# Reordering the front of an eight-core decoder layer: second x part before the first weight tile, two token tiles per v0 weight tile, attention's products behind the filler's halo rounds

## The chip, the cores and the metric

The kernel runs on the 8 cores of one Trainium2 chip. Every core gets its own window of tokens and computes without talking to the others. The time is device microseconds of the slowest core; the three timed runs of the kernel before took 364.54, 364.80 and 365.17 us.

## What is computed

The reference is one decoder layer over 512 tokens of width 1024, in float32 (cut to what matters here):

```python
h = rmsnorm(x, norm_pre_mix)
p = h @ w_in                                   # 1024 x 8192
xa, ga, q, fz, vi, og, gate_a, gate_b = jnp.split(p, split_idx, axis=-1)
ya = rg_lru(causal_dwconv(xa, ...), ...) * gelu(ga)
ob = hgrn2(q, fz, vi, lb_all[l])               # gated linear attention, 8 heads
yb = head_rmsnorm(ob) * silu(og)
mix = sigmoid(gate_a) * (ya @ w_branch_a) + sigmoid(gate_b) * (yb @ w_branch_b)
x = x + rmsnorm(mix @ w_out, norm_post_mix)
u_gate, u_val = jnp.split(causal_dwconv(rmsnorm(x, norm_pre_ffn) @ w_up, ...), 2, axis=-1)
x = x + rmsnorm((gelu(u_gate) * u_val) @ w_down, norm_post_ffn)
```

## The kernel before

Each core owns 64 output tokens. It reads a window of 512 tokens that ends at its own ones, because both mixers carry state along the sequence; what only the own tokens need (q, ga, og, the gates, the branches, the feed-forward part) is computed for these 64 and two halo tokens. Everything is written out by hand: one function for each engine, run in the order of its text, with semaphores between them.

**Weights.** All big weights come as tiles of 128x2048 floats (1 MB) through a ring of 7 buffers, `w_raw`, to which free memory is added later. SyncE (SP) issues the loads in the order of `LOAD`. For products that reach over all 512 tokens, a tile is split in two parts, `w_hi` (rounded) and `w_lo` (the rest), and a product is three matmuls: hi by hi, hi by the activations' lo part, lo by hi. ScalarE (ACT) makes `w_hi` by a copy (`split_hi`, L594) and VectorE (DVE) makes `w_lo` by a subtraction (`split_lo`, L876). Products for the own tokens alone use `w_raw` as it is.

**The front.** `x` arrives in four parts of 128 tokens (`window(t)` on SP, L483). For each part, ACT makes the root mean square (`x_rms`, L604 to L608), DVE scales it into `h_tm` (`h_scale`, L929), TensorE (PE) turns it by eight transposes (`turn`, L1225), ACT copies the rounded part out of PSUM (`turn_hi`, L613) and DVE makes the rest (`turn_lo`, L936). The scaling needs the gain row, which PE spreads over the partitions (L1238). `keep_warm` (L1232) issues matmuls of the identity by itself, whose results nobody reads.

**v0** is the first product: values for heads 0 to 3, all 512 tokens. It has two weight tiles, v0a (input channels 0 to 511) and v0b (the others). `v_product` goes token tile by token tile: for each of the four, 8 hi matmuls (L1248, L1249) and 4 lo matmuls (L1253) with v0a, then the same with v0b, and between the two the turning of the next part of x. The first tile's `w_hi` is made by DVE (L946), the second's by ACT. ACT moves each finished token tile to `v_tm` (`v_tile`, L632), which frees its PSUM bank for the tile after the next one. Then comes `own_whole("q")`.

**The heads.** For head j, PE computes the forget gate's product (`over_tokens`, L1356, L1357, L1360), the gates and outputs of head j-1, the xa product, turns the keys, and then fills with products for the own tokens, named in `SLOTS[j]`: `own_rounds` (L1264, four matmuls of 32 columns each side by side in the array, for 64 own tokens) and `halo_rounds` (L1274, for the halo). `attend(j)` holds two products of attention: keys by values (L1429, eight matmuls) and keys by queries (L1432). In heads 1, 2, 5 and 6 (`own_product`) it stands between own and halo rounds, in heads 0 and 4 (`own_whole`) between the own rounds of the two halves, in head 3 inside v1 after its second token tile. In head 7 it is written out apart, behind the own rounds of the first branch half. Behind `attend(j)` on DVE is `state(j)`, which copies both results to SBUF for `outputs(j)`, called in the next head. The halo rounds signal `tile_done`, for which SP waits before it loads into the same buffers.

The first of these orders is set by a few lines of the PE function:

```python
            turn(0)
            keep_warm(5, 5)
            ...
            v_product(0, None)
            pe.wait_ge(h_own_ready, 2)
            own_whole("q", ("v0.2", "v0.3"))
```

Of the kernel before, what the change touches and what calls it, by code (L numbers as in the profile page):

```python
# [8 lines left out]
ALU = mybir.AluOpType  # L9
# [143 lines left out]
def layer(nc, x, mask_in, wts, par, lru, gains, out):  # L153
    ctx = ExitStack()
    with ctx:
# [165 lines left out]
        lo_ready = sem("lo_ready")  # L321
        tile_done = sem("tile_done")
# [141 lines left out]
        def _(sp):  # L464
# [21 lines left out]
            sp.dma_start(g_row[:, :], gains[G_PRE:G_PRE + 1, :]).then_inc(g_pre_landed, 16)  # L486
            tile(LOAD[0])
            window(1)
# [96 lines left out]
        def _(act):  # L585
# [30 lines left out]
            x_rms(0)  # L616
            turn_hi(0)
            x_rms(1)

            act.wait_ge(hi_ready, 1)  # L620
            split_hi(TILE["v0b"])
            turn_hi(1)
# [85 lines left out]
            act.wait_ge(h_scaled, 2 * 2)  # L708
            v_tile(0, 0)
            turn_hi(2)  # L710
# [160 lines left out]
        def _(dve):  # L871
# [72 lines left out]
            turn_lo(0, [0])  # L944
            dve.wait_ge(w_landed[RAW_SLOT[0]], 16)
            V.tensor_scalar(w_hi[0][:, :], w_raw[RAW_SLOT[0]][:, :], 1.0, None, ALU.mult).then_inc(hi_ready, 1)  # L946
            split_lo(TILE["v0a"])
            turn_lo(0, [1])
            h_scale(1)
            split_lo(TILE["v0b"])  # L950
            turn_lo(1)
# [258 lines left out]
        def _(pe):  # L1210
# [30 lines left out]
            keep_warm(5, 5)  # L1241
# [71 lines left out]
            def v_product(g, prior, after=None):  # L1313

                tiles = [TILE[f"v{g}a"], TILE[f"v{g}b"]]
                for t in range(NT):
                    psum = bank[B_OWN + t % 2][:, :]
                    if t >= 2:
                        pe.wait_ge(own_read, READ[f"v{g}.{t - 2}"])
                    elif prior:  # L1320
                        pe.wait_ge(own_read, READ[prior[t]])

                    toks = slice(P * t, P * t + P)
                    for b, n in enumerate(tiles):
                        pe.wait_ge(h_ready, 2 * t + b + 1)
                        blocks = range(KT * b, KT * b + KT)
                        if t == 0:
                            hi_landed(n)
                        for k in blocks:
                            over_hi(psum, n, h_hi[:, k, toks], h_lo[:, k, toks], k, k == 0)  # L1330
                        if t == 0:
                            lo_landed(n)
                        for k in blocks:
                            ins = over_lo(psum, n, h_hi[:, k, toks], k, k == KD - 1)
                        if b == 0 and t == NT - 1:
                            ins.then_inc(tile_done, 1)
# [366 lines left out]
```

## Time and profile before

| what | value |
|---|---|
| timed runs, median (lowest to highest) | 364.80 us (364.54 to 365.17) |
| the profiled execution's own time | 364.55 us |
| its span, slowest core (core 6) | 362.8 us |
| spans of the eight cores | 361.1 to 362.8 us |
| PE busy (core 6) | 352.9 us, 97% |
| DVE, ACT, POOL busy | 49%, 41%, 12% |
| DMA, mean over the span | 239 GB/s, 86.72 MB |

The span runs from the first to the last instruction of a core; the execution's own time has 1.75 us around it. A start in the profile is given from the span's start. A matmul's end in it is modelled, and matmuls overlap: how long one takes of PE's time is read from one start to the next, not from its duration. A plain float32 matmul shows as two records, so `keep_warm(5, 5)` is one row of x10 and the 16 matmuls of own rounds one of x32; a transpose or a matmul with hi and lo parts shows as one.

### The profile page before, as it was taken

What the parts mean: (1) busy time and instruction counts of PE and PEld (TensorE: products, weight loads), DVE (VectorE), ACT (ScalarE), POOL (GpSimd) and SP (SyncE); (2) the same over time, 40 slices, a digit from 0 to 9 for tenths busy, and PEclk for the clock granted to TensorE, in tenths of its full rate; (3) what the DMA queues carried; (4) which work ended last, traced back from release to release, by engine and by line L of the source; (5) the groups of instructions that cost most, each with busy time, mean ns of one, the idle gap of its engine ahead of it and who ended that gap; (6) DMA issues with size and microseconds to landing.
All of it is one profiled execution on the core that took longest, in us unless ns stands there. A gap on an engine that the chain in (4) does not pass through costs nothing.

```text
span 362.8 us, 7012 instructions; the slowest of 8 cores (361.1 to 362.8 us)
## 1 busy us (share of the span) xinstructions
PE 352.9 (97%) x2917; PEld 212.4 (59%) x2917; DVE 177.1 (49%) x372; ACT 148.4 (41%) x256; POOL 43.5 (12%) x79
## 2 busy tenths in 40 slices
PE   6899999999999999999999999999999999999993
PEld 3778467377585787886485776854434444346331
DVE  1775725306958476047528377464532255333701
ACT  3563521037474671276265573646001432223211
POOL 1001003006041140005004050301000000000000
PEclk9999999999999999999999999999999999999997
DMA  7999869468363605042395727979999999999991
GB/s 205 327 304 288 316 240 314 153 201 264 139 211 116 233 15 217 2 121 126 118 300 181 248 85 231 342 244 315 286 351 349 320 375 338 310 338 323 339 343 34
DMA packets 14056, 86.72 MB, mean 239 GB/s; under 512 B 1719, under 2 KB 2759, under 8 KB 4040
## 3 DMA queue, kind: packets, MB, share of 16 engines
q1 hardware_dynamic: 13474, 86.00, 70.9%
q8 instruction: 23, 0.38, 0.4%
q10 hardware_dynamic: 550, 0.27, 0.3%
q14 instruction: 9, 0.07, 0.1%
HBM read 85.73 MB, written 0.26 MB: 237 GB/s over the span
## 4 chain that ended last, share of the span: by engine, by line
PE 93%; DMA 4%; ACT 1%; DVE 1%; SPq 0%; issue 0%; ACTq 0%
PE bank L1264 25%; PE bank L1274 13%; PE bank L1356 9%; PE bank L1360 8%; PE bank L1357 8%; PE bank L1618 5%; PE bank L1253 4%; DMA w_raw<-weights_dram 4%; PE bank L1248 4%; PE bank L1249 4%; PE bank L1429 3%; PE bank L1406 1%; PE bank L1368 1%; PE bank L1408 1%; PE bank L1407 1%; PE bank L1600 1%
## 5 line engine op out<-in xcount | busy, mean ns | idle before, releaser
L1356 PE MATMUL bank<-h_hi,w_hi 128*128 128x512 f32 x128 | 52.0, 406 | 0.0
L1357 PE MATMUL bank<-h_lo,w_hi 128*128 128x512 f32 x128 | 50.4, 394 | 0.0
L1264 PE MATMUL bank<-w_raw,g_f 128*32 128x512 f32 x320 | 36.3, 594 | 0.0
L1264 PE MATMUL bank<-w_raw,h_own 128*32 128x512 f32 x320 | 36.2, 595 | 0.0
L876 DVE TENSOR_TENSOR w_lo<-w_raw,w_hi 128x2048 fp32r<-128x2048 f32 x12 | 27.4, 2286 | 14.6 <-ACT w_hi L594 14.6
L1360 PE MATMUL bank<-h_hi,w_lo 128*128 128x512 f32 x128 | 32.3, 395 | 0.0
L1356 PEld LDWEIGHTS bank<-h_hi,w_hi 128*128 128x128 f32 x128 | 24.1, 188 | 8.0 <-issue 2.9
L981 DVE TENSOR_SCALAR f_t<-k_t,hc 128x512 f32<-128x512 f32 x8 | 3.9, 487 | 50.5 <-ACT k_t L744 50.5
L567 POOL TENSOR_TENSOR k_t<-k_t,f_t 128x445 f32<-128x445 f32 x8 | 8.3, 1040 | 161.9 <-DVE f_t L986 161.9
L1360 PEld LDWEIGHTS bank<-h_hi,w_lo 128*128 128x128 f32 x128 | 24.1, 188 | 5.7
L1248 PE MATMUL bank<-w_hi,h_hi 128*128 128x512 f32 x64 | 26.4, 412 | 1.0 <-ACT w_hi L594 1.0
L1357 PEld LDWEIGHTS bank<-h_lo,w_hi 128*128 128x128 f32 x128 | 24.1, 188 | 4.9
L1249 PE MATMUL bank<-w_hi,h_lo 128*128 128x512 f32 x64 | 25.7, 401 | 0.0
L1006 DVE SCALAR_TENSOR_TENSOR xc<-bank,pv,xc 128x512 f32<-128x512 f32 (+3 forms) x32 | 23.9, 747 | 3.0 <-PE bank L1360 2.1
L594 ACT ACTIVATE w_hi<-w_raw 128x2048 fp32r<-128x2048 f32 x11 | 21.1, 1916 | 9.6 <-DMA w_raw<-weights_dram 5.0
L1173 DVE TENSOR_SCALAR u_c<-bank,pv 128x64 f32<-128x64 f32 x22 | 6.5, 338 | 33.0 <-ACT u_c L842 33.0
L1264 PEld LDWEIGHTS bank<-w_raw,h_own 128*32 128x32 f32 x320 | 9.5, 109 | 19.6 <-issue 19.1
L1264 PEld LDWEIGHTS bank<-w_raw,g_f 128*32 128x32 f32 x320 | 9.8, 110 | 18.8 <-issue 17.9
L1618 PE MATMUL bank<-w_raw,yf 128*64 128x512 f32 x88 | 19.4, 596 | 0.0
L1274 PE MATMUL bank<-w_raw,h_own 128*32 128x256 f32 x320 | 18.6, 380 | 0.0
L1274 PE MATMUL bank<-w_raw,g_f 128*32 128x256 f32 x320 | 18.2, 379 | 0.0
L1182 DVE SCALAR_TENSOR_TENSOR u_c<-bank,pv,u_c 128x64 f32<-128x64 f32 x88 | 17.8, 275 | 0.0
(222 smaller groups left out, 534.5 us busy)
## 6 DMA issues: line engine op xcount, KB each, us to landing
w_raw<-weights_dram SPq DMA_DIRECT2D x77, 1024.0 KB, 15.0
x_in<-x_dram SPq DMA_DIRECT2D x4, 512.0 KB, 11.9
lru_w<-lru_w_dram SPq DMA_DIRECT2D x1, 1024.0 KB, 21.2
v_own<-v_tm ACTq DMA_DIRECT2D x2, 132.0 KB
valid<-there_dram SPq DMA_DIRECT2D x1, 256.0 KB, 23.4
x_own<-x_dram SPq DMA_DIRECT2D x2, 128.0 KB, 14.3
g_post<-gains_dram SPq DMA_DIRECT2D x2, 128.0 KB, 12.5
g_pref<-gains_dram SPq DMA_DIRECT2D x2, 128.0 KB, 10.7
```

The costliest lines, as they stand in the source:

```text
L594: A(w_hi[PART_SLOT[n]][:, :], w_raw[RAW_SLOT[n]][:, :], ACT.Copy).then_inc(hi_ready, 1)
L876: V.tensor_tensor(w_lo[PART_SLOT[n]][:, :], w_raw[RAW_SLOT[n]][:, :], w_hi[PART_SLOT[n]][:, :].bitcast(F32), ALU.subtract).then_inc(lo_rea ...
L1006: V.scalar_tensor_tensor(out=xc[j % 2][:, step:T], in0=bank[B_XA][:, 0:T - step], scalar=pcol(j, LRU_TAPS - 1 - step), in1=xc[j % 2][:, st ...
L1182: V.scalar_tensor_tensor(out=uc[:, v, :], in0=src[:, t:t + OWN], scalar=col(pv, O_FFN + FPB * (4 * g + v) + t), in1=uc[:, v, :], op0=ALU.m ...
L1248: MM(psum, xh, part_of(w_hi, n, k), start=first, stop=False)
L1249: return MM(psum, xl, part_of(w_hi, n, k), start=False, stop=False)
L1264: ins = MM(acc[Q * q:Q * q + Q, :], x[:, k0 + k, t:t + Q], w_raw[RAW_SLOT[tiles[q // 2]]][:, HALF * k:HALF * k + HALF], start=first and k ...
L1274: ins = MM(acc[Q * q:Q * q + Q, :], x[:, k0 + k, 0:Q], w_raw[RAW_SLOT[tiles[q // 2]]][:, c:c + QUART], start=first and k == 0, stop=last a ...
L1356: MM(psum, part_of(w_hi, k), h_hi[:, k, :], start=k == 0, stop=False)
L1357: MM(psum, part_of(w_hi, k), h_lo[:, k, :], start=False, stop=False)
L1360: ins = MM(psum, part_of(w_lo, k), h_hi[:, k, :], start=False, stop=k == KD - 1)
L1618: ins = MM(bank[2][OWN * b:OWN * b + OWN, :], yf[:, kb, :], w_raw[RAW_SLOT[n]][:, HALF * (2 * b + k):HALF * (2 * b + k) + HALF], start=kb ...
```

## The change

On SP, the second part of x is issued ahead of the first weight tile. On ACT, `x_rms(1)` moves ahead of `turn_hi(0)`, and `turn_hi(1)` ahead of the split of v0b; later `turn_hi(2)` moves ahead of `v_tile(0, 0)`. On DVE, `h_scale(1)` stands between the two halves of `turn_lo(0)`, `w_hi` of v0a is made in two halves with a semaphore of its own for the first, and `turn_lo(1)` comes before the subtraction for v0a. On PE, `turn(1)` follows `turn(0)`, `keep_warm` grows from 5 to 10 products, and v0 takes token tiles 0 and 1 together through v0a and then through v0b (tiles 2 and 3 follow one by one, with the turning of parts 2 and 3 inside). In heads 0, 1, 2, 4, 5 and 6 `attend(j)` is called after the own and the halo rounds. No arithmetic is added or taken out but for five products of `keep_warm`. Buffers, the order of the later loads and the values computed are the same.

```diff
@@ SP
             window(0)
             sp.dma_start(g_row[:, :], gains[G_PRE:G_PRE + 1, :]).then_inc(g_pre_landed, 16)
+            window(1)
             tile(LOAD[0])
-            window(1)
             tile(LOAD[1])
@@ ACT
             x_rms(0)
+            x_rms(1)
             turn_hi(0)
-            x_rms(1)
-
+            turn_hi(1)
             act.wait_ge(hi_ready, 1)
             split_hi(TILE["v0b"])
-            turn_hi(1)
             x_rms(2)
             x_rms(3)
...
             act.wait_ge(h_scaled, 2 * 2)
+            turn_hi(2)
             v_tile(0, 0)
-            turn_hi(2)
             v_tile(0, 1)
@@ DVE
             h_scale(0)
             turn_lo(0, [0])
+            h_scale(1)
+            turn_lo(0, [1])
             dve.wait_ge(w_landed[RAW_SLOT[0]], 16)
-            V.tensor_scalar(w_hi[0][:, :], w_raw[RAW_SLOT[0]][:, :], 1.0, None, ALU.mult).then_inc(hi_ready, 1)
+            for c in (slice(0, WT // 2), slice(WT // 2, WT)):
+                V.tensor_scalar(w_hi[0][:, c], w_raw[RAW_SLOT[0]][:, c], 1.0, None, ALU.mult)\
+                    .then_inc(first_hi if c.start == 0 else hi_ready, 1)
+            turn_lo(1)
+            dve.wait_ge(first_hi, 1)
             split_lo(TILE["v0a"])
-            turn_lo(0, [1])
-            h_scale(1)
             split_lo(TILE["v0b"])
-            turn_lo(1)
             h_scale(2)
@@ PE
             turn(0)
-            keep_warm(5, 5)
+            turn(1)
+            keep_warm(3, 10)
...
+            def v0_product():
+
+                a, b = TILE["v0a"], TILE["v0b"]
+                pe.wait_ge(first_hi, 1)
+                v_hi(0, 0, 0, range(0, KT // 2))
+                hi_landed(a)
+                v_hi(0, 0, 0, range(KT // 2, KT))
+                v_hi(0, 1, 0)
+                lo_landed(a)
+                v_lo(0, 0, 0)
+                v_lo(0, 1, 0)
+                hi_landed(b)
+                v_hi(0, 0, 1)
+                v_hi(0, 1, 1)
+                lo_landed(b)
+                v_lo(0, 0, 1)
+                turn(2)
+                v_lo(0, 1, 1)
+                for t in (2, 3):
+                    pe.wait_ge(own_read, READ[f"v0.{t - 2}"])
+                    v_hi(0, t, 0)
+                    v_hi(0, t, 1)
+                    if t == 2:
+                        turn(3)
+                    v_lo(0, t, 0)
+                    v_lo(0, t, 1)
...
                 if len(SLOTS[j]) == 2:
                     w = SLOTS[j][0][:-1]
-                    own_whole(w, PRIOR[w], between=lambda: attend(j))
+                    own_whole(w, PRIOR[w])
+                    attend(j)
                     continue
-                for i, f in enumerate(SLOTS[j]):
+                for f in SLOTS[j]:
...
-                        own_product(f[:-1], f[-1], PRIOR[f[:-1]], between=None if i else lambda: attend(j))
+                        own_product(f[:-1], f[-1], PRIOR[f[:-1]])
+                        attend(j)
```

`v_hi(g, t, b)` are the 8 hi matmuls of token tile t with weight tile a or b, `v_lo` the 4 lo ones. v1's product (`v1_product`) keeps the order it had.

**What moved on PE at the front.** Before, from the first turning on (h_tm0 and h_tm1 are parts 0 and 1 of x, turned; w_hi0 and w_lo0 are v0a's; banks 2 and 3 collect token tiles 0 and 1):

```order
L1225 MATMUL bank0<-ident_66,h_tm0_92 128x128 x4
L1225 MATMUL bank1<-ident_66,h_tm0_92 128x128 x4
L1232 MATMUL bank5<-ident_66 128x128 x5
L1248 MATMUL bank2<-w_hi0_56,h_hi_74 128x512
...
L1253 MATMUL bank2<-w_lo0_57,h_hi_74 128x512 x4
L1225 MATMUL bank4<-ident_66,h_tm1_93 128x128 x4
L1225 MATMUL bank5<-ident_66,h_tm1_93 128x128 x4
```

Now:

```order
L1228 MATMUL bank0<-ident_66,h_tm0_92 128x128 x4
L1228 MATMUL bank1<-ident_66,h_tm0_92 128x128 x4
L1228 MATMUL bank4<-ident_66,h_tm1_93 128x128 x4
L1228 MATMUL bank5<-ident_66,h_tm1_93 128x128 x4
L1235 MATMUL bank3<-ident_66 128x128 x10
L1252 MATMUL bank2<-w_hi0_56,h_hi_74 128x512
...
L1257 MATMUL bank2<-w_lo0_57,h_hi_74 128x512 x4
L1257 MATMUL bank3<-w_lo0_57,h_hi_74 128x512 x4
```

The eight transposes of part 1 and ten products of `keep_warm` now stand ahead of the first matmul of v0.

**What moved on PE in a head.** Before, the filler of head 1 (L1264 own rounds, L1274 halo rounds, L1429 and L1432 attention, then the next head's gate product):

```order
L1264 MATMUL bank<-w_raw_49,h_own 32x512 x2
L1429 MATMUL bank<-v_tm,kd_tm 64x128 x8
L1432 MATMUL bank<-q_in,k_in 66x66
L1274 MATMUL bank<-w_raw_54,h_own 32x256 x2
...
L1274 MATMUL bank<-w_raw_49,h_own 32x256 x2
L1356 MATMUL bank<-h_hi,w_hi_56 128x512
```

Now:

```order
L1268 MATMUL bank<-w_raw_49,h_own 32x512 x2
L1278 MATMUL bank<-w_raw_54,h_own 32x256 x2
...
L1278 MATMUL bank<-w_raw_49,h_own 32x256 x2
L1467 MATMUL bank<-v_tm,kd_tm 64x128 x8
L1470 MATMUL bank<-q_in,k_in 66x66
L1394 MATMUL bank<-h_hi,w_hi_56 128x512
```

The halo rounds now follow the own rounds directly, and attention's products stand between halo rounds and the next gate product.

**What moved on ACT at the front** (L604 to L608 the root mean squares, L613 the rounded copy of a turned part, L594 the split of a weight tile). Before:

```order
L608 ACTIVATE rs_c<-rs_c 128x1
L613 ACTIVATE h_hi<-bank 128x4x128 x2
L604 ACTIVATE junk,ssq<-x_in 128x1024
L606 ACTIVATE rs_c<-ssq,eps_col 128x1
L608 ACTIVATE rs_c<-rs_c 128x1
L594 ACTIVATE w_hi_58<-w_raw_50 128x2048
L613 ACTIVATE h_hi<-bank 128x4x128 x2
```

Now:

```order
L609 ACTIVATE rs_c<-rs_c 128x1
L605 ACTIVATE junk,ssq<-x_in 128x1024
L607 ACTIVATE rs_c<-ssq,eps_col 128x1
L609 ACTIVATE rs_c<-rs_c 128x1
L614 ACTIVATE h_hi<-bank 128x4x128 x4
L595 ACTIVATE w_hi_58<-w_raw_50 128x2048
```

The second root mean square, with its wait for part 1 of x, now stands ahead of the copies of part 0.

## Rows read from the trace of the kernel before

**Rows 1.** Spans and mean granted clock of cores 2 and 6.
```profile
core 2: 362.5 us, clock 0.995
core 6: 362.8 us, clock 0.995
```
**Rows 2.** PE's waits on core 6 (total us, times, longest), one of four.
```profile
PE bank L1248 <- ACT w_hi L594: 1.0, 1, 1.0
```
**Rows 3.** PE timeline, core 6: start, duration, line, operation.
```profile
8.54 2.03 PE L1225 MATMUL bank<-ident,h_tm 128*128 128x128 f32 x8
10.36 2.34 PE L1232 MATMUL bank<-ident 128*128 128x128 f32 x10
12.36 0.77 PE L1248 MATMUL bank<-w_hi,h_hi 128*128 128x512 f32 x1
...
13.35 0.63 PE L1248 MATMUL bank<-w_hi,h_hi 128*128 128x512 f32 x1
```
**Rows 4.** Chain that ended last, core 6: start, length, what.
```profile
2.45 13.55 DMA w_raw<-weights_dram
...
23.43 0.93 PE bank L1253 x4
24.36 0.87 PE bank L1225 x8
...
40.08 7.00 PE bank L1264 x64
```
**Rows 5.** DVE timeline at the front, core 6.
```profile
10.32 0.69 DVE L936 TENSOR_TENSOR h_lo<-bank,h_hi 128x512 fp32r<-128x512 f32 x1 [0.93 <-ACT h_hi L613]
10.93 1.22 DVE L946 TENSOR_SCALAR w_hi<-w_raw 128x2048 fp32r<-128x2048 f32 x1
12.18 2.29 DVE L876 TENSOR_TENSOR w_lo<-w_raw,w_hi 128x2048 fp32r<-128x2048 f32 x1
...
14.99 1.40 DVE L929 SCALAR_TENSOR_TENSOR h_tm<-x_in,rs_c,bank 128x512 f32<-128x512 f32 x2
```
**Rows 6.** ACT timeline at the front, core 6.
```profile
11.50 1.06 ACT L604 ACTIVATE junk<-x_in 128x1024 f32<-128x1024 f32 x1 [0.29 <-DMA x_in<-x_dram]
...
24.83 1.09 ACT L613 ACTIVATE h_hi<-bank 128x512 fp32r<-128x512 f32 x2 [2.18 <-PE bank L1225]
28.05 0.60 ACT L632 ACTIVATE v_tm<-bank 128x512 f32<-128x512 f32 x1 [2.13 <-PE bank L1253]
```
**Rows 7.** PE timeline, core 1.
```profile
7.69 2.03 PE L1225 MATMUL bank<-ident,h_tm 128*128 128x128 f32 x8
...
11.46 0.48 PE L1248 MATMUL bank<-w_hi,h_hi 128*128 128x512 f32 x1
```
**Rows 8.** PE timeline, core 2: the start of the q product.
```profile
38.94 3.64 PE L1264 MATMUL bank<-w_raw,h_own 128*32 128x512 f32 x32
```
**Rows 9.** PE timeline, core 6, the filler of head 1 and attention inside it.
```profile
89.56 3.64 PE L1264 MATMUL bank<-w_raw,h_own 128*32 128x512 f32 x32
93.14 1.24 PE L1429 MATMUL bank<-v_tm,kd_tm 128*64 128x128 f32 x16
94.31 0.33 PE L1432 MATMUL bank<-q_in,k_in 128*66 128x66 f32 x2
94.57 1.93 PE L1274 MATMUL bank<-w_raw,h_own 128*32 128x256 f32 x32
...
96.43 0.50 PE L1356 MATMUL bank<-h_hi,w_hi 128*128 128x512 f32 x1
```
**Rows 10.** PE timeline, core 6, head 0: own rounds followed by halo rounds.
```profile
67.98 3.64 PE L1264 MATMUL bank<-w_raw,h_own 128*32 128x512 f32 x32
71.44 3.64 PE L1274 MATMUL bank<-w_raw,h_own 128*32 128x256 f32 x64
```
**Rows 11.** PE timeline, core 6, head 3: attention's last product, then v1.
```profile
144.09 0.33 PE L1432 MATMUL bank<-q_in,k_in 128*66 128x66 f32 x2
144.23 0.48 PE L1248 MATMUL bank<-w_hi,h_hi 128*128 128x512 f32 x1
```

More of the change, by code:

```diff
@@ L321, in layer @@
         lo_ready = sem("lo_ready")
+        first_hi = sem("first_hi")
         tile_done = sem("tile_done")
@@ L1311, in own_whole @@
                 halo_rounds(b, h_own, KT, bank[B_HALO][:, halo_acc], False, True).then_inc(tile_done, 2)
-            def v_product(g, prior, after=None):
-                tiles = [TILE[f"v{g}a"], TILE[f"v{g}b"]]
-                for t in range(NT):
[L1317 to L1336, printed above, removed]
-                        if b == 0 and g == 0 and t + 1 < NT:
-                            turn(t + 1)
-                    if t < NT - 1:
-                        ins.then_inc(part_done, 1)
-                    else:
-                        ins.then_inc(tile_done, 1)
-                    if after and t == 1:
-                        after()
@@ new lines, in v_hi, with v_lo @@
+            def v_hi(g, t, b, blocks=range(KT)):
+                n, toks = TILE[f"v{g}" + "ab"[b]], slice(P * t, P * t + P)
+                if g == 0:
+                    pe.wait_ge(h_ready, 2 * t + b + 1)
+                for k in blocks:
+                    kb = KT * b + k
+                    over_hi(bank[B_OWN + t % 2][:, :], n, h_hi[:, kb, toks], h_lo[:, kb, toks], k, kb == 0)
+            def v_lo(g, t, b):
+                n, toks = TILE[f"v{g}" + "ab"[b]], slice(P * t, P * t + P)
+                for k in range(KT):
+                    kb = KT * b + k
+                    ins = over_lo(bank[B_OWN + t % 2][:, :], n, h_hi[:, kb, toks], k, kb == KD - 1)
+                if t == NT - 1:
+                    ins.then_inc(tile_done, 1)
+                elif b == 1:
+                    ins.then_inc(part_done, 1)
@@ new lines, in v1_product @@
+            def v1_product(prior, between):
+                a, b = TILE["v1a"], TILE["v1b"]
+                for t in range(NT):
+                    pe.wait_ge(own_read, READ[f"v1.{t - 2}" if t >= 2 else prior[t]])
+                    if t == 0:
+                        hi_landed(a)
+                    v_hi(1, t, 0)
+                    if t == 0:
+                        lo_landed(a)
+                    v_lo(1, t, 0)
+                    if t == 0:
+                        hi_landed(b)
+                    v_hi(1, t, 1)
+                    if t == 0:
+                        lo_landed(b)
+                    v_lo(1, t, 1)
+                    if t == 1:
+                        between()
@@ L1445, in summed @@
                 MM(o_sum, ones[:, :], o_sq[:, :], start=True, stop=True).then_inc(o_summed, 1)
[L1447 removed]
+            v0_product()
             pe.wait_ge(h_own_ready, 2)
@@ L1466, in _ @@
                     w = SLOTS[j][0][:-1]
-                    own_whole(w, PRIOR[w], between=lambda: attend(j))
+                    own_whole(w, PRIOR[w])
+                    attend(j)
                     continue
-                for i, f in enumerate(SLOTS[j]):
+                for f in SLOTS[j]:
                     if f == "v1":
-                        v_product(1, ("ogT0", "ogT1"), after=lambda: attend(j))
+                        v1_product(("ogT0", "ogT1"), between=lambda: attend(j))
                     else:
-                        own_product(f[:-1], f[-1], PRIOR[f[:-1]], between=None if i else lambda: attend(j))
+                        own_product(f[:-1], f[-1], PRIOR[f[:-1]])
+                        attend(j)
             j = HEADS - 1
```

1 line of the change is left out of this document (removed).

## The prediction

> **What bounds the kernel now.** I read the spans of the cores first, then PE's waits, then the chain that ended last, and then the timelines of the front engine by engine.
>
> The table of the page has PE busy for 97% of core 6's span, and the list of its waits is short: of four entries, the only one behind the start that this change can touch is 1.0 us for the rounded part of the second weight tile [rows 2]. The chain says where that comes from: v0b was issued at 2.45 us and landed at 16.0 [rows 4], ACT split it, and PE stood. From 40.08 us on, the start of the q product [rows 4], PE is the bound nearly without a gap. So two things can move the time: when v0 ends, and what PE itself spends behind that. The rest of the span after v0 is much the same on every core: core 6 starts q at 40.08 and ends at 362.8, so 322.7 us; core 2 starts it at 38.94 and ends at 362.5, so 323.6 [rows 1, 4, 8]. Core 6 was 1.1 us later at q and not made up for it. A microsecond at the front is therefore a microsecond of the time, as far as the slowest core goes.
>
> **The front, part by part.** I work on core 6.
>
> *Arrival.* Before, part 1 of x landed at 11.5 us [rows 6] behind x part 0 and v0a, 2 MB in all. Now 1 MB lies ahead of its end and it must land before v0a did; v0a was there when DVE took it at 10.93 [rows 5]. So part 1 lands between some 5 and 10.9 us; I take 7 to 8. v0a takes the old place of part 1, about 11.5. Both stand in the same queue, so v0b's landing, at 16.0, does not move.
>
> *The turning of part 1.* DVE has `h_lo` of the first half of part 0 done at 10.93 [rows 5], and goes straight to the two scalings, 1.40 us together [rows 5]: the first is done at 11.7, the second at 12.3. ACT has its root mean square (the square is 1.06 us [rows 6], and two small steps follow) done before that if part 1 lands by 8 or 9. PE, done with part 0 at 10.4, waits some 1.3 us. It then turns part 1. The eight transposes of part 0 took 8.54 to 10.36, 1.82 us [rows 3]; so these go from 11.75 to about 13.5.
>
> *keep_warm.* This is the costliest step. Five of its products took 10.36 to 12.36, 2.0 us, at a clock that was still the lower one of its two levels (1.2 GHz): v0's first matmul starts at 12.36 and its third at 13.35 (0.43 us each, and a little more for the first), against 0.93 us for four, 0.23 each, at 2.4 GHz later on [rows 3, 4]. The mean granted clock of 0.995 [rows 1] hides this start. Ten at that rate are 4.0 to 4.2 us. They are over at 13.5 + 4.1 = 17.6. At the higher clock they would be 2.1, over at 15.6. Which of the two? When the clock rose is read on two cores. On core 1 the unbroken run of transposes and products began at 7.69, and the first matmul at 11.46 is already short (0.48 against 0.77 on core 6): the rise came no later than 3.8 us after the start of the run [rows 7, 3]. On core 6 the run began at 8.54, and the matmul at 13.35 is still long: more than 5.2 us after [rows 3]. The change breaks the run by the 1.3 us of waiting. If it counts anew from 11.75, the rise comes between 15.5 and 17 or later, and `keep_warm` ends between 13.5 + 2.0 + 1.1 = 16.6 and 17.6. With eight cores and the slowest one counting, I take 17.6.
>
> Meanwhile the data are there earlier: DVE makes `h_lo`'s second half (0.61, the distance of its first two rows) and the first half of `w_hi`, 0.6, by 13.6, all of `w_hi` by 14.2, `h_lo` of part 1 by 15.5, and the subtraction for v0a, 2.29, by 17.8; v0b's own by 20.3 as before [rows 5]. So v0 waits for none of them: it starts at 17.6 where it started at 12.36, and asks for v0a's lo part 3.7 us later, at 21.3, for v0b's hi part at 23.2 and its lo part at 26.9. The 1.0 us wait is gone, with 5 us to spare for a late v0b.
>
> *v0 itself.* 96 matmuls (4 token tiles by 24) at 0.2325 (four in 0.93 [rows 4]) are 22.3 us, and two turnings of 0.87 [rows 4] 1.7. One new wait: token tile 2 goes to the bank of tile 0, which ACT frees, and ACT now makes the two copies of part 2 first. From the start of turn(2): ACT's first copy starts 0.6 later, the two take 1.09, the move 0.60 [rows 6], so the bank is free at 2.3; PE is back after 0.87 + 0.93 = 1.8. That is 0.5 us of standing. turn(3) has two sets of lo matmuls (1.86) behind it, which cover its copies. Sum: 22.3 + 1.7 + 0.5 = 24.5, and v0 ends at 17.6 + 24.5 = 42.1, against 40.08. **Core 6: +2.0 us.** Core 2 had no such late v0b; its q product goes from 38.94 [rows 8] to about the same 42.1, **+3.2 us**. Before, v0 took 27.7 us on core 6, so the new order itself runs better by 3.2 (one turning outside, no slow start, no wait), but it starts 5.2 later.
>
> *What lies behind on other engines.* SP refills v0a's buffer after its subtraction, some 3.4 us later than now; v0b's is unchanged. SP already waits there in order, and the queue ahead holds several megabytes; I cost it at nothing. Should that cover be missing, the split of P1 would be late, which PE needs only near 75 us.
>
> **Attention behind the halo rounds.** Nothing is added, but PE loses time wherever it goes from one kind of matmul to another. In head 1 the stretch from own rounds to the next gate product is 89.56 to 96.43, 6.87 us [rows 9]. Own rounds that halo rounds follow directly take 3.46 [rows 10], not 3.58; the halo rounds with the step out of them 1.86; keys by values 1.17 [rows 9]; keys by queries, when a wide matmul follows, 0.14 [rows 11] instead of 0.26. Together 6.63: 0.24 us saved. In heads 0 and 4 the same two steps go, from inside the own rounds. Six heads: **-1.5 us** (bounds: 0 if such steps only change places, 0.7 if only the first is saved). DVE's `state` waits 1.9 us longer (about 7 in heads 0 and 4). Behind it on DVE is only the next head's decay, which needs the next gate product, and that ends later than this; `outputs` comes after that product and the gates too. So I cost the delay at nothing. Buffers come free 1.4 us earlier: no gain while PE waits for no weights.
>
> **Sum.** Core 6: 362.8 + 2.0 - 1.5 = 363.3. Core 2: 362.5 + 3.2 - 1.5 = 364.2. Which core is slowest depends on what core 2 has more behind v0, 0.9 us, and I take the middle, 363.8, 1.0 us over the old slowest span. The profiled execution took 364.55, which would be 365.55; the median of the runs is 364.8, 0.25 above it, and I predict **365.8 us**, +0.3%. A difference under 0.2%, 0.7 us, cannot be told from none here.
>
> **The rivals.**
>
> 1. *The clock rises in spite of the pause* (or early in each core's run). `keep_warm` then takes 2.1 us, v0 starts at 15.6 and ends at 40.1. The late v0b costs nothing any more, so core 6 ends at 361.3 and core 2 at 362.2, 1.5 and 0.6 under the old slowest span: 363.3 to 364.2 us as a median. This is the case on the other side. The point from which it decides is a q start of 40.7 on core 2 (38.94 + 1.5 + the 0.3 that it ended ahead of core 6), so `keep_warm` over by 16.2, so a rise by 14.8 us: any earlier one on all cores makes the kernel faster. For it: core 1's early rise. Against it: eight cores have to do so, and core 6's run needed more than 5.2 us without a pause. Chance 0.32, of which 0.24 are faster by over 0.2%.
> 2. *The steps between kinds of matmul are not saved*, since each new neighbour costs what the old one did. The front stays: 365.8 + 1.5 = 367.3. Against it are rows 10 and 11. The Trainium skill, "TensorE: Matmul & The Clock Gate", section "Step-by-step: what each phase is for", has the drain of one matmul overlap the fill of the next, so that the distance is the columns alone. By that rule the six moves would save nothing, and the time would be this rival's. The trace does not agree: 3.58 against 3.46 us for the same matmuls, by what follows them. Chance 0.10.
> 3. *Part 1 of x lands late*, after about 8 us. Then ACT, which stands at it, copies part 0 late, and DVE's whole chain slips, with all of `keep_warm` behind it: by 1 us for a landing at 9, and 366.8. Chance 0.08.
>
> **How the numbers follow.** The forecast has 0.45; as it lies just above the bound of 365.5, 0.35 of that is slower and 0.10 the same. The first rival gives 0.24 faster and 0.08 the same, the second and third 0.18 slower. The last 0.05 I give to faster, for a core 2 that does not need its 0.9 us with other rises of the clock. That makes 0.29 faster, 0.18 the same and 0.53 slower. The range has to take in both signs: from 363.3, the first rival's lower end, to 367.2, nearly the second's value. The forecast's own range is 365.0 to 366.6: `keep_warm` over at 16.6 to 17.6 on the slowest core and the saving at 0.7 to 1.5.
>
> **What would show it.** In the new profile: the `keep_warm` row of x20 starting near 13.5 and lasting 4.1 us (2.1 in the first rival); v0's first matmul at 17.6; no wait of PE for `w_hi` or `w_lo` in v0, one of 0.5 for `v_tm`; q at 42.1 on most cores, with less spread than before; the stretch of head 1 at 6.6 us; from q to the end 1.5 us less than now. I am wrong if q starts by 40.5 on all cores, or if the remainder behind q is as long as before.

## The result and the profile after

| | kernel before | changed kernel |
|---|---|---|
| median of the runs (lowest to highest) | 364.80 us (364.48 to 365.25) | 366.38 us (365.24 to 366.64) |
| profiled execution, its slowest span | 364.55, 362.8 (core 6) | 366.38, 364.6 (core 3) |
| start of q, by core | 38.3 to 40.0 us | 40.7 to 42.5 us |
| heads: from q to the first branch product | 196.4 us on all cores | 194.8 us on all cores |
| from q to the end, by core | 322.7 to 323.6 us | 321.1 to 322.1 us |

The changed kernel takes 1.0036 times as long (95% interval 1.0021 to 1.0052, five runs of each, side by side): slower by 1.3 us. From q on every core is faster than before. The front is longer on every core, and on six of the eight by more than that; cores 2 and 6 end 0.7 us earlier than they did. In some executions of a kernel a die has a lower granted clock and the time is over 1% longer: every ratio below leaves these out, the medians of the experiments do not.

The shortest and the longest span of the changed kernel, and their clocks:

```profile
core 2: 361.8 us, clock 0.997
core 3: 364.6 us, clock 0.997
```

The front on core 3, as the timeline of PE gives it (start, duration, line; L1228 turns, L1235 is `keep_warm`, L1252 and L1253 are v0's hi matmuls, L1257 its lo ones, L1268 the own rounds):

```profile
8.47 2.03 PE L1228 MATMUL bank<-ident,h_tm 128*128 128x128 f32 x8
11.65 1.97 PE L1228 MATMUL bank<-ident,h_tm 128*128 128x128 f32 x8 [1.16 <-DVE h_tm L929]
13.41 4.41 PE L1235 MATMUL bank<-ident 128*128 128x128 f32 x20
17.53 0.52 PE L1252 MATMUL bank<-w_hi,h_hi 128*128 128x512 f32 x1
17.89 0.39 PE L1253 MATMUL bank<-w_hi,h_lo 128*128 128x512 f32 x1
...
28.71 1.17 PE L1257 MATMUL bank<-w_lo,h_hi 128*128 128x512 f32 x4
30.25 0.50 PE L1252 MATMUL bank<-w_hi,h_hi 128*128 128x512 f32 x1 [0.36 <-ACT v_tm L632]
...
42.47 1.06 PE L1268 MATMUL bank<-w_raw,h_own 128*32 128x512 f32 x8
```

Against [rows 3]: `turn(1)` follows after a pause, `keep_warm` takes 4.12 us from its start to v0's, the full price of ten products at the lower clock, and v0's first matmul starts at 17.53, 5.2 us later than core 6's did. v0 is then at the higher clock at once and needs 24.94 us.

On other cores the clock rose inside `keep_warm`. Core 6, the same view:

```profile
7.85 2.02 PE L1228 MATMUL bank<-ident,h_tm 128*128 128x128 f32 x8
11.64 1.97 PE L1228 MATMUL bank<-ident,h_tm 128*128 128x128 f32 x8 [1.77 <-DVE h_tm L929]
13.40 3.02 PE L1235 MATMUL bank<-ident 128*128 128x128 f32 x20
16.18 0.48 PE L1252 MATMUL bank<-w_hi,h_hi 128*128 128x512 f32 x1
```

Here the row runs from 13.40 to 16.18, 2.78 us. At 0.41 us for a product at the lower clock (4.12 for ten) and half of it at the higher, that is some 3.5 products at the lower clock, called cold ones from here on, and a rise near 14.8: an estimate from these two rows. Over the eight cores v0 starts between 15.9 and 17.5.

The pause has two causes. On core 3 part 1 of x was there, and ACT's square for it began at 7.27; the pause of 1.16 us is DVE's chain. On core 5 part 1 was itself late. ACT on core 5, then DVE on core 5:

```profile
8.59 1.06 ACT L605 ACTIVATE junk<-x_in 128x1024 f32<-128x1024 f32 x1 [2.70 <-DMA x_in<-x_dram]
...
10.21 1.06 ACT L614 ACTIVATE h_hi<-bank 128x512 fp32r<-128x512 f32 x2
```

```profile
10.82 0.69 DVE L936 TENSOR_TENSOR h_lo<-bank,h_hi 128x512 fp32r<-128x512 f32 x1 [2.27 <-ACT h_hi L614]
11.43 1.40 DVE L929 SCALAR_TENSOR_TENSOR h_tm<-x_in,rs_c,bank 128x512 f32<-128x512 f32 x2
```

ACT stands 2.70 us at part 1 and copies part 0 only after it. So `h_lo` and the scaling come late, and `turn(1)` starts at 12.22 instead of 11.65. This is the third rival's mechanism, with a slip of 0.6 us on core 5 where the rival had 1; on cores 0 and 6 part 1 was late too (ACT began its square at 7.83 and 8.01), and the pauses of the three are 1.6 to 2.5 us.

The filler of head 1, PE on core 3, answers to [rows 9]:

```profile
91.72 3.64 PE L1268 MATMUL bank<-w_raw,h_own 128*32 128x512 f32 x32
95.17 1.91 PE L1278 MATMUL bank<-w_raw,h_own 128*32 128x256 f32 x32
97.01 1.24 PE L1467 MATMUL bank<-v_tm,kd_tm 128*64 128x128 f32 x16
98.19 0.33 PE L1470 MATMUL bank<-q_in,k_in 128*66 128x66 f32 x2
98.33 0.48 PE L1394 MATMUL bank<-h_hi,w_hi 128*128 128x512 f32 x1
```

91.72 to 98.33 is 6.61 us, against 6.87 before: own rounds 3.45, halo rounds 1.84, keys by values 1.18, keys by queries 0.14.

Last, waits of PE over core 3's whole span (total us, times, longest):

```profile
...
PE bank L1228 <- DVE h_tm L929: 1.2, 1, 1.2
...
PE bank L1658 <- DMA w_raw<-weights_dram: 0.5, 1, 0.5
PE bank L1252 <- ACT v_tm L632: 0.4, 1, 0.4
```

The wait for v0b's hi part [rows 2] is gone on every core. The wait at L1658 is the down product standing for one of its last weight tiles, near the end of the program. Four cores show it after (3, 5 and 7 with 0.5 us each, core 0 with 0.3), three before (1, 2 and 5, 0.4 to 0.5). In the down product's own matmuls, first to last, it shows as 20.83 us on core 3, against 19.7 to 20.0 on the four cores that do not wait; from q to the first of them all eight cores take the same 295.4 to 295.5. So what a core ends with is set by its start of q and by this wait.

### The profile page after: what moved, and what is told of

The parts are those of the page before. It is cut to its first block, busy times and chain, and to the rows that moved or that the text cites. A ratio compares the mean times of both kernels' runs of the same rounds, so it can differ in the third digit from the quotient of the medians.

```text
span 364.6 us, 7031 instructions; the slowest of 8 cores (361.8 to 364.6 us)
## 1 busy us (share of the span) xinstructions
PE 353.8 (97%) x2927; PEld 214.7 (59%) x2927; DVE 177.7 (49%) x373; ACT 148.7 (41%) x256; POOL 43.3 (12%) x79
## 4 chain that ended last, share of the span: by engine, by line
PE 86%; DMA 10%; ACT 1%; SPq 1%; DVE 1%; issue 0%; ACTq 0%
PE bank L1268 23%; PE bank L1278 12%; DMA w_raw<-weights_dram 9%; PE bank L1394 8%; PE bank L1398 8%; PE bank L1395 8%; PE bank L1252 4%; PE bank L1253 4%; PE bank L1257 4%; PE bank L1467 3%; PE bank L1235 1%; PE bank L1228 1%; PE bank L1444 1%; PE bank L1241 1%; PE bank L1446 1%; PE bank L1445 1%
## 5 line engine op out<-in xcount | busy, mean ns | idle before, releaser
L1268 PE MATMUL bank<-w_raw,g_f 128*32 128x512 f32 x320 | 36.3, 594 | 0.0
L1268 PE MATMUL bank<-w_raw,h_own 128*32 128x512 f32 x320 | 35.8, 594 | 0.0
L1252 PE MATMUL bank<-w_hi,h_hi 128*128 128x512 f32 x64 | 25.8, 402 | 0.4 <-ACT v_tm L632 0.4
L1253 PE MATMUL bank<-w_hi,h_lo 128*128 128x512 f32 x64 | 25.2, 393 | 0.0
L984 DVE TENSOR_SCALAR f_t<-k_t,hc 128x512 f32<-128x512 f32 x8 | 3.9, 487 | 39.5 <-ACT k_t L744 39.5
L1268 PEld LDWEIGHTS bank<-w_raw,h_own 128*32 128x32 f32 x320 | 9.7, 110 | 20.7 <-issue 20.3
L1268 PEld LDWEIGHTS bank<-w_raw,g_f 128*32 128x32 f32 x320 | 9.8, 110 | 18.8 <-issue 17.9
L1658 PE MATMUL bank<-w_raw,yf 128*64 128x512 f32 x88 | 19.8, 597 | 0.7 <-DMA w_raw<-weights_dram 0.5
L1185 DVE SCALAR_TENSOR_TENSOR u_c<-bank,pv,u_c 128x64 f32<-128x64 f32 x88 | 17.8, 275 | 0.0
```

The lines of the kernel that those rows point to most:

```text
L1185: V.scalar_tensor_tensor(out=uc[:, v, :], in0=src[:, t:t + OWN], scalar=col(pv, O_FFN + FPB * (4 * g + v) + t), in1=uc[:, v, :], op0=ALU.m ...
L1252: MM(psum, xh, part_of(w_hi, n, k), start=first, stop=False)
L1253: return MM(psum, xl, part_of(w_hi, n, k), start=False, stop=False)
L1268: ins = MM(acc[Q * q:Q * q + Q, :], x[:, k0 + k, t:t + Q], w_raw[RAW_SLOT[tiles[q // 2]]][:, HALF * k:HALF * k + HALF], start=first and k ...
L1658: ins = MM(bank[2][OWN * b:OWN * b + OWN, :], yf[:, kb, :], w_raw[RAW_SLOT[n]][:, HALF * (2 * b + k):HALF * (2 * b + k) + HALF], start=kb ...
```

## The experiments

The theory: PE's pause keeps the clock low past it, `keep_warm` is then paid in full ahead of work that is ready, and the heads gain by themselves. The rivals: the new order of v0 is what costs, or the heads' moves give nothing. The experiments ran on four chips, each set beside runs of the kernel before on the same chip, and the ratio is always to the kernel before. An expected time is meant for a chip on which that kernel takes 364.8 us. "Cores" means the eight cores of the profiled execution.

**e1_heads_only.** The kernel before, with the heads' moves alone:

```diff
-                    own_whole(w, PRIOR[w], between=lambda: attend(j))
+                    own_whole(w, PRIOR[w])
+                    attend(j)
```

and the same for `own_product`.

> The kernel before with only the second part of the change: attend(j) behind the halo rounds in heads 0, 1, 2, 4, 5, 6; the front is the old one. Theory (the heads save 1.6 us of steps between kinds of matmul, whatever the front): q starts at 38.3 to 40.0 us as before, from q to the first product of the branches 194.8 us instead of 196.4, time 363.2 us, ratio 0.9957. Rival (the shorter heads are an effect of the later front, for instance of transfers that have had more time): 196.4 us as before, time 364.8 us.

Measured: 363.24 us beside 364.95 of the kernel before, ratio 0.9955 (0.9939 to 0.9971). The heads take 194.7 to 194.8 us on every core. q starts where it did, at 38.2 to 39.4. PE on core 0, head 1:

```profile
88.69 3.64 PE L1264 MATMUL bank<-w_raw,h_own 128*32 128x512 f32 x32
92.15 1.91 PE L1274 MATMUL bank<-w_raw,h_own 128*32 128x256 f32 x32
...
95.16 0.33 PE L1432 MATMUL bank<-q_in,k_in 128*66 128x66 f32 x2
95.30 0.48 PE L1356 MATMUL bank<-h_hi,w_hi 128*128 128x512 f32 x1
```

6.61 us, as in the changed kernel. This half of the change is a gain of 1.6 us, and the kernel with it alone beats both.

**e2_front_only.** The changed kernel with the heads as before:

```diff
-                    own_whole(w, PRIOR[w])
-                    attend(j)
+                    own_whole(w, PRIOR[w], between=lambda: attend(j))
```

> The changed kernel with attend(j) put back between own and halo rounds; the new front stays. Theory (the front costs 3.2 us on the slowest core, the heads give 1.6 back): q at 41 to 42.5 us, heads 196.4 us, time 368.0 us, ratio 1.0088. Rival (the two parts are not additive, since a down product that waits for transfers takes up what the heads give): 366.4 to 367.2 us.

Measured: 367.78 us, ratio 1.0068 (1.0047 to 1.0090); heads 196.4, q at 40.4 to 42.4 (41 to 42.5 were expected). The expected 1.0088 lies inside the interval, near its end. So the front costs some 2.5 us and the heads give back 1.6: the two halves add up to the change's 1.0036 within their intervals (0.9955 times 1.0068 is 1.0023).

**e3_no_keep_warm.** The changed kernel without the filler in front of v0:

```diff
             turn(1)
-            keep_warm(3, 10)
```

> The changed kernel without the ten products of keep_warm behind turn(1). Theory (v0 starts when keep_warm ends, and the products take 3 to 4.1 us of PE for nothing): v0's first matmul at 13.5 to 14.0 us, its first ones 0.43 us apart until the clock rises between 15.5 and 17.6, no wait for w_hi or w_lo, q at 39.0 to 40.2, time 363.6 us (363.0 to 364.3). Rival (the products only fill time in which PE would be slow or would wait for the weight tile's parts anyway): q at 41.5 or later, time 365.5 to 366.4 us.

Measured: 364.25 us, ratio 0.9981 (0.9966 to 0.9995); v0 starts at 13.3 to 14.0 and q at 38.7 to 40.0, as expected, or up to 0.3 us earlier. PE on core 2:

```profile
7.82 2.03 PE L1228 MATMUL bank<-ident,h_tm 128*128 128x128 f32 x8
11.44 1.97 PE L1228 MATMUL bank<-ident,h_tm 128*128 128x128 f32 x8 [1.59 <-DVE h_tm L929]
13.30 0.80 PE L1251 MATMUL bank<-w_hi,h_hi 128*128 128x512 f32 x1
...
17.30 0.46 PE L1252 MATMUL bank<-w_hi,h_lo 128*128 128x512 f32 x1
17.59 0.39 PE L1251 MATMUL bank<-w_hi,h_hi 128*128 128x512 f32 x1
```

Nine or ten of v0's own matmuls now run at the lower clock, 0.43 us from start to start, and from 17.3 on at the higher. On the eight cores the rise came between 14.4 and 17.3. On the mean of the eight cores v0 starts 3.4 us earlier than with the filler, and q only 2.3, since the cold time now lies in v0; but its matmuls still do half their work in it, where the filler did none. The gain in the time, 0.9981 against 1.0036, is 2.0 us. The median lies 0.7 us above the expected 363.6, inside the range given for it, and has a hint of its own. The down product waited for bytes on cores 2, 4 and 6 for 0.9, 1.4 and 1.2 us, and these three have the longest spans of the eight (362.2 to 362.3); they are also the three whose q starts latest. Beside e1, measured on the same chip, e3 is a second result: it has the heads' gain and no filler, and still takes 1.0 us more than the old front with that gain (364.25 against 363.24; the two intervals just overlap). So `keep_warm` is most of what the new front costs, and not quite all: v0's cold matmuls behind the open pause are what the traces show beside it.

**e4_gap_filled.** Three products in the pause, none behind it:

```diff
             turn(0)
+            keep_warm(3, 3)
             turn(1)
-            keep_warm(3, 10)
```

> The changed kernel with three products of keep_warm between turn(0) and turn(1), where PE paused 1.2 us, and none behind turn(1). Theory (the pause is why the clock rises only at 15.5 to 17.6 us; without it the rise comes as in the kernel before, between 11.4 and 14.3): v0 starts at 13.5 to 14.0 us with matmuls 0.23 us apart from the second or third on, q at 38.0 to 38.7 us on all cores but those on which part 1 of x is late, time 362.0 to 362.5 us. Rival (the pause does not matter to the rise): as without keep_warm, q at 39.0 to 40.2, 363.6 us.

PE on core 1:

```profile
8.34 2.03 PE L1228 MATMUL bank<-ident,h_tm 128*128 128x128 f32 x8
10.16 1.49 PE L1235 MATMUL bank<-ident 128*128 128x128 f32 x6
11.53 1.76 PE L1228 MATMUL bank<-ident,h_tm 128*128 128x128 f32 x8
13.38 0.50 PE L1252 MATMUL bank<-w_hi,h_hi 128*128 128x512 f32 x1
13.72 0.39 PE L1253 MATMUL bank<-w_hi,h_lo 128*128 128x512 f32 x1
```

On all eight cores v0 is at the higher clock from its first or second matmul on, at 13.1 to 13.9 us, where e3, with the same start of v0 and the pause left open, needed until 14.4 to 17.3. q starts at 38.2 to 38.9 on every core, earlier by 3 us than in the changed kernel and with far less spread. That part of the theory holds in this execution: with the pause filled the rise comes earlier. On core 0 a pause of 0.94 us was left (cores 3 and 6: 0.81 and 0.25), and here the rise came inside `turn(1)` all the same. e8 and e11, with the same front, show that this is not so in every execution. v0 now starts as early as the data allow: on cores 0, 3, 4 and 6 PE stands 0.5 us for the first half of `w_hi`.

The time fell short: 363.48 us, ratio 0.9959 (0.9940 to 0.9979), where 0.993 was expected. The profiled execution was the fastest of the nine, 362.12 us, with spans of 359.3 to 360.4, as expected; the others took up to 364.7.

**e5_keep_warm_5, e6_keep_warm_20, e7_x1_behind.** The dose of the filler, and part 1 of x back behind the first weight tile:

```diff
-            keep_warm(3, 10)
+            keep_warm(3, 5)
```

```diff
-            window(1)
             tile(LOAD[0])
+            window(1)
```

In e6 the number is 20.

> The changed kernel with five products of keep_warm behind turn(1) instead of ten. Theory (v0 starts when they end; whatever runs before the rise of the clock runs at half rate, so useful matmuls get half of that time's work done and keep_warm none): v0's first matmul at 15.4 to 15.7 us, q at 39.5 to 41.2 us, between the kernels with none and with ten, time 365.2 us. Rival (the start of v0 is held by something else, and ten products fit in front of it): q at 41 to 42.5, time 366.4 us.

> The changed kernel with twenty products of keep_warm behind turn(1) instead of ten. Theory: the clock rises at 15.5 to 17.6 us all the same, so the ten more run at the higher rate, 2.1 us; v0 starts at 18.3 to 19.7 us, q at 42.9 to 44.6, nothing takes it back, time 368.5 us. Rival (a product of keep_warm costs 0.4 us wherever it stands): 4.1 us more, 370.5 us.

> The changed kernel with the second part of x issued behind the first weight tile again, all else as changed. Theory (the new order of ACT and DVE stands on the early part: ACT waits for it ahead of the copies of part 0): part 1 lands near 11.5 us, ACT's first copy comes at 13.3, turn(1) at 14.7, keep_warm ends at 19.8 to 20.7, q at 44.4 to 45.2, time 369.0 us. Rival (keep_warm's length hides the landing): 366.4 us.

| on one chip (kernel before: 366.61 us) | median, us | ratio (95%) | v0 starts (a core) | q starts |
|---|---|---|---|---|
| e5, 5 products | 366.59 | 0.9993 (0.9978 to 1.0007) | 14.6 (6), 15.9 (3) | 39.5 to 41.7 |
| e6, 20 products | 369.07 | 1.0066 (1.0043 to 1.0089) | 18.5 (5) | 42.9 to 45.7 |
| e7, part 1 behind v0a | 371.4 | 1.0117 (1.0087 to 1.0148) | 20.9 (3) | 44.5 to 46.3 |

With 0, 5, 10 and 20 products the ratios are 0.9981, 0.9993, 1.0036 and 1.0066. The first two can't be told apart by their intervals, though v0 and q start later with five; more filler costs, and 20 cost less than twice 10 since the clock rises inside the row. PE on core 5 in e6:

```profile
13.57 5.16 PE L1235 MATMUL bank<-ident 128*128 128x128 f32 x40
18.48 0.47 PE L1252 MATMUL bank<-w_hi,h_hi 128*128 128x512 f32 x1
```

Twenty products in 4.91 us, where core 3 of the changed kernel paid 4.12 for ten. In e6, q was later than expected on cores 0 and 3, whose part 1 of x came late (pauses of 2.7 and 3.1 us), and in e5 by 0.5 us on core 3. e5's ratio is a little better than the 1.001 expected, which lies just outside its interval.

In e7 the order of v0 stays but its supply is taken away. PE on core 3:

```profile
8.48 2.03 PE L1228 MATMUL bank<-ident,h_tm 128*128 128x128 f32 x8
15.00 1.97 PE L1228 MATMUL bank<-ident,h_tm 128*128 128x128 f32 x8 [4.49 <-DVE h_tm L929]
16.76 4.43 PE L1235 MATMUL bank<-ident 128*128 128x128 f32 x20
20.89 0.54 PE L1252 MATMUL bank<-w_hi,h_hi 128*128 128x512 f32 x1
```

The pause is 4.49 us and the filler cold again. The changed order on SP is worth 3.4 us to v0's start on this core; without it the whole change costs 1.0117. The ratio is the expected one; q came up to 1.1 us later than expected, on the six cores where part 1 landed latest.

**e8_gap_filled_move.** e4, and ACT moves v0's first token tile before it copies part 2:

```diff
-            turn_hi(2)
             v_tile(0, 0)
+            turn_hi(2)
```

> The kernel with three products of keep_warm between turn(0) and turn(1) and none behind (it took 0.9959 of the time before), and now v_tile(0, 0) again ahead of turn_hi(2) on ACT. Theory (token tile 2 waits 0.4 us for its bank because ACT makes the two copies of part 2 first): that wait of PE for v_tm goes, a shorter one of 0.1 to 0.3 us for h_lo or h_hi takes its place, q is 0.1 to 0.4 us earlier, 38.0 to 38.7, time 363.2 us, not to be told from the other. Rival (the copies are what PE needs first, and their delay costs as much as the bank did): q as without the swap, 38.2 to 38.9.

Measured: 365.0 us on a chip where the kernel before takes 366.61, ratio 0.9943 (0.9922 to 0.9965). Waits of PE on core 2:

```profile
PE bank L1252 <- DVE w_hi L949: 0.5, 1, 0.5
PE bank L1252 <- DVE h_lo L936: 0.3, 1, 0.3
```

The wait for `v_tm` (0.4) becomes one for `h_lo` (0.3), so the edit gains 0.1 us in the trace, as expected, and nothing that the time can tell. Its ratio is the best of the study, but e1, e4 and e8 do not differ from one another by their intervals: no front tried here has been shown to beat the old one.

q is not as expected. Up to v0 the edit changes nothing against e4, yet q starts at 38.2 to 40.7 where 38.0 to 38.7 were expected. PE on core 2, whose part 1 of x was late (ACT began its square at 8.90):

```profile
12.54 1.31 PE L1228 MATMUL bank<-ident,h_tm 128*128 128x128 f32 x8 [1.49 <-DVE h_tm L929]
14.40 0.80 PE L1252 MATMUL bank<-w_hi,h_hi 128*128 128x512 f32 x1 [0.54 <-DVE w_hi L949]
...
17.55 0.48 PE L1253 MATMUL bank<-w_hi,h_lo 128*128 128x512 f32 x1
17.86 0.40 PE L1252 MATMUL bank<-w_hi,h_hi 128*128 128x512 f32 x1
```

The three products left a pause of 1.49 us. The transposes behind it took 1.3 us, less than the 1.8 that they take at the lower clock, so the clock was up for part of them. It fell again while PE stood 0.54 us for `w_hi`: from 14.5 to 16.5 us the granted clock reads 0.50, and v0's first matmuls go every 0.43 us until 17.7. q starts at 40.72, and this core has the longest span of the eight, 363.3 us. On core 4, with a pause of 0.88, less than core 0's in e4, the rise came near 15.5, and on core 5, with no pause at all, near 14.9. The down product waited as well, on seven cores, for up to 1.5 us.

**e9 to e12: the down product's bytes.** In e4's one trace q is as expected, so what it lacks must lie behind q, or in executions that have no trace. From the down product's first matmul to the start of the next one behind it (L1671), cores without a wait need 20.5 us and others more (up to 21.6 in the changed kernel, 22.8 in e8, 23.2 in e5). To take the wait away, the loads of the down tiles fetch only their first half; the products then use what the other half of the buffer held, so these kernels do not compute the layer's last product, and their time is that of the schedule alone:

```diff
-                sp.dma_start(w_raw[slot][:, :], wts[n]).then_inc(w_landed[slot], 16)
+                if TILES[n].startswith("down"):
+                    sp.dma_start(w_raw[slot][:, 0:WT // 2], wts[n][:, 0:WT // 2]).then_inc(w_landed[slot], 16)
```

e9 is the kernel before with this edit, e10 the changed one, e11 and e12 e4's.

> The kernel before, with only the first half of each of the eleven down tiles loaded (0.5 MB instead of 1 MB); the down product runs over the same buffers, the other half of which holds an earlier tile, so its values are not the layer's. It measures what the down product waits for its weights. Theory (the down product's 20.5 to 21.4 us spread over the cores before is a wait for the last tiles' bytes, and it differs by core and run): 20.5 us on all cores, no wait for a transfer from q to the end, the rest behind q 322.6 to 322.8 us on every core, 0.3 to 0.8 us less than the kernel before, ratio 0.998. Rival (the spread has another cause): 20.5 to 21.4 as before, ratio 1.000.

> The changed kernel with half of each down tile loaded, as in the run beside it. Theory (the change is the front plus the heads; the waits of the down product are noise on both): rest behind q 321.0 to 321.2 us on all cores, q at 40.5 to 42.9, so 0.4 to 1.3 us over the kernel before with half tiles, the measured difference of the two whole kernels. Rival (the down product's waits are part of the change's cost, since the heads' 1.6 us are lost to them): no more than 0.3 us over the kernel before with half tiles, or below it.

> The kernel with the pause filled (three products of keep_warm between turn(0) and turn(1), none behind) with half of each down tile loaded. Theory (with whole tiles it came out at 0.9959 and not at the 0.993 expected, because the down product waits for its bytes when PE gets there earlier): q at 38.2 to 38.9 on most cores, down product 20.5 us on all, 2.5 to 3.3 us under the kernel before with half tiles, ratio to it 0.992. Rival (what is missing lies at the front, on cores where part 1 of x is late): q up to 40 or more on some core, and 1.5 to 2 us under it.

> The kernel with the pause filled and half of each down tile loaded once more, since the chip of the last three runs granted a mean clock of 0.92 to 0.95 and its times cannot be set beside the others. Theory (the shortfall of the filled pause with whole tiles is the down product's wait for bytes): with a granted clock near 1.0, the down product takes 20.5 us on all cores, the rest behind q is 321.0 to 321.2, and the ratio to the kernel before with whole tiles is 0.991 to 0.993, against 0.994 to 0.996 with whole tiles. Rival (the shortfall lies at the front): ratio 0.994 to 0.996, with q at 40 or more on some core.

Measured: e9 380.87 us, ratio to the kernel before 0.9952 (0.9935 to 0.9969); e10 388.26, 1.0084 (1.0044 to 1.0125); e11 386.49, 1.0057 (1.0031 to 1.0083). On the chip that they ran on, the kernel before took 382.67 us. None is the expected ratio (0.998 for e9, 0.992 for e11, and for e10 at most 1.3 us over e9). In e9 to e11, 24 core profiles, no PE waits for a transfer from q to the end, where full tiles gave waits of up to 2.4 us. So the wait is one for bytes. What it costs in the time was not measured, because these executions differ in their clock. Spans and clocks of e11, and of e12 on another chip:

```profile
core 0: 376.5 us, clock 0.947
core 7: 382.7 us, clock 0.920
```

```profile
core 0: 371.0 us, clock 0.959
...
core 7: 410.3 us, clock 0.838
```

With five to eight hundredths of the clock missing, and not the same on each core or in each kernel, a difference of 1 us can't be read from the medians. The starts can be read: e11's rival, q at 40 or more on some core because part 1 of x is late, did come. On core 1 the square began at 8.50, the pause was 1.15 us, v0's matmuls were cold until 17.8 and q started at 40.45; core 3, with a pause of 0.78, was cold until 15.9. The theory's 20.5 us of down product held on six cores of e11; cores 6 and 7, at the lowest clock, took 22.2 and 22.4. e12 repeated e11 and fell to a chip that granted still less (412.07 us, beside 413.77 of the kernel before); nothing follows from it.

## Why the prediction came out as it did

The forecast was 365.8 us, slower, in a range of 363.3 to 367.2; the median is 366.38. By its steps:

- **`keep_warm` ahead of ready work.** Predicted to start near 13.5 and to last 4.1 us: 13.41 and 4.12 on core 3. Shown as the main cause by e3, e5 and e6: less filler, less time, and more with more. The 4.1 hold on the slowest core only; elsewhere it came down to 2.8. The range of rises, predicted as 15.5 to 17 or later, was 14.8 (core 6) to about 17.5 (core 3).
- **The pause.** Predicted 1.3 us; 1.16 on core 3, 1.6 to 2.5 on cores 0, 5 and 6 by a late part 1 of x. That it holds the clock down was read from two cores before. e4 beside e3 bears it out on eight, with rises by 13.1 to 13.9 against 14.4 to 17.3; but a filled pause is no guarantee, as cores 2, 4 and 5 of e8 show.
- **v0.** Predicted 24.5 us with a stall of 0.5 for `v_tm`; 24.94 on core 3. The stall is 0.36 by the profile's wait, which begins at a modelled end. From start to start it is the four lo matmuls' 1.54 us (28.71 to 30.25) less 0.93, so 0.61. The other 0.3 is not shown; steps between hi matmuls, lo matmuls and turnings would fit it. No matmul waited for v0b.
- **q.** Predicted 42.1 on most cores and with less spread. The slowest core has 42.47, two more 42.1 and 42.4, but the others 40.7 to 41.8: the spread stayed at 1.7 us, since the clock rose at its own time on each core.
- **The heads.** Predicted -1.5 us, measured -1.6 on all cores; head 1 6.63 predicted, 6.61 measured. That PE loses time at steps between kinds of matmul, and not just by columns, is shown by e1, the second rival's test. The Trainium skill, "TensorE: Matmul & The Clock Gate", section "Step-by-step: what each phase is for", says that the drain of one matmul overlaps the fill of the next; for six reorderings of the same matmuls the runs show 1.6 us all the same, between shapes that differ.
- **The delays costed at nothing.** DVE's `state` now waits for attention's products, 11.7 us in two places. Behind it the waits for the next head's gate shrank (39.5 us in total on core 3, 50.5 on core 6 before), and the heads got shorter as computed. No PE wait for the P1 tiles shows.
- **The step that was mis-sized** is the slowest core. I took the middle between core 6 (322.7 us behind q before) and core 2 (323.6). Core 3 is the second case in full, 42.47 + 322.13 = 364.6: its q was late by 0.4, and its remainder 0.5 over the middle's 321.65, together 0.8 by the spans. Its remainder is 1.07 us over that of core 2, and the down product's 20.83 us against 19.73 are all of that. The same holds of the 0.9 us that I took as something core 2 has more behind q: 0.8 of it is the down product, 20.63 us on core 2 before and 19.83 on core 6. It is a wait that moves from core to core (in the changed kernel core 2 has none), and not a trait of core 2, so that the middle came near is in part luck. Cores 5 and 7 have a late q and this wait as well. Less the 0.25 that I added for the median, this is the 0.6 us between 365.8 and 366.38.

The first rival, a rise in spite of the pause, came nearest on cores 6 and 2, which start q at 41.04 and 40.74; no core was under the 40.7 from which it decides. The second is refuted by e1. The third happened in small, on three cores; e7 shows it at full size, with the square of part 1 starting at 11.1 to 12.9 us and a ratio of 1.0117.

Open: how much each of two things takes from e4's expected 0.993. e4's own trace is of its fastest execution and has little of either. e8's is of its median one, and set beside it shows both: e8's slowest core ends 2.9 us later (363.3 against 360.4), of which 1.8 are a later q (40.72 against 38.88), by a late part 1 of x and cold matmuls, and 1.0 the down product's wait (21.25 against 20.24 us). The two ran on different chips, and the half tiles gave no time that could be compared, so the shares in e4 itself stay open. That the wait grows because the kernel ahead gets shorter is not shown either: e7, the longest kernel, has the longest one, 2.4 us.

## What to carry to other kernels

Put filler matmuls where TensorE would stand, not where its next work is ready: at the lower clock a useful matmul still does half its work per microsecond, and a filler none. Group matmuls of one kind: a step into or out of the 32-column matmuls cost here some 0.13 us (own rounds 3.58 with it and 3.45 without, keys by queries 0.26 and 0.14). Leaving out two in each of six heads gave 1.6 us on every core, and was the one sure gain. Before building a new front, measure what it can give: with the pause filled it came to the same time as the old one. With the slowest of eight cores counting, cost a front on the core with the worst of each term, not on the middle: in the changed kernel the three cores with the latest q (3, 5 and 7) were also the three with the longest wait at the end.

## What the runs showed of the hardware

- With a pause of 1.2 to 2.2 us in a run of transposes the clock rose at 14.4 to 17.3 us (e3), with the pause filled by 13.1 to 13.9 (e4). Shorter pauses had no fixed effect: 0.94 us left the rise early on core 0 of e4, 0.88 and 0.78 went with rises at 15.5 and 15.9 (core 4 of e8, core 3 of e11).
- The clock can rise and fall again around such a pause: behind one of 1.49 us (core 2 of e8) eight transposes took 1.3 us, in part at the higher clock, then PE stood 0.54 us, and the matmuls after that ran at the lower clock until 17.7 (granted clock 0.50). Core 1 of e11 shows the same, behind a pause of 1.15.
- Early in a kernel the profile's granted clock can read 1.00 while the clock is still low: on core 2 of e3 it does from 13.5 to 17 us, where matmuls of 512 columns go every 0.43 us. Read the rise from the distances of the starts.
- Cores that do the same work rise at different times: 14.8 to 17.5 in one execution of the changed kernel, though their runs began within 0.9 us of each other.
- The mean granted clock on the four chips of the experiments was 0.994 to 0.999 on two, 0.92 to 0.95 on the third and 0.84 to 0.96 on the fourth, where the kernel before takes 364.95, 366.61, 382.67 and 413.77 us. A change of 0.4% can be measured on the first two alone.
